# A hybrid decoder layer on eight cores: the first stage walked tile by tile, and the chunk loop of the state-space part in a new order on three engines

## The diff under test

In the first stage `walk` gets separate steps q(T, g), k(T) and v(t) and mixes them tile by tile with attention, transposes, normalisation and z. The q weights come raw in one DMA, k and v in a second, dt in a third; DVE then brings q's into its layout with two copies. Tiles 2 and 3 of x and the bf16 constants are loaded ahead of the f32 constants; the transposed tiles from 8 on are copied by ACT; POOL issues `wz` behind tile 8. Below is TensorE's order in the first stage from the first k on, before:

The core of the diff, first stage and TensorE's chunk loop:

```diff
-def walk(hn, ht, qkv, blk, z, samp):
+def walk(hn, ht, q, k, v, blk, z, samp):
...
     hn(0)
     hn(1)
-    for t in range(4):
-        hn(t + 2)
...
-    qkv(0)
-    for t in range(4, 8):
...
-    for i in range(4):
-        hn(10 + i)
-        blk(i)
...
+    ht(0)
+    hn(2)
...
+    k(0)
+    v(0)
+    v(1)
+    hn(4)
+    v(2)
+    v(3)
+    ht(4)
+    hn(5)
+    q(0, 0)
+    q(0, 1)
+    ht(5)
+    hn(6)
+    q(0, 2)
+    ht(6)
+    hn(7)
+    q(0, 3)
+    ht(7)
+    hn(8)
+    for T in range(1, 4):
+        for p in range(4):
+            q(T, p)
+            if p == 1:
+                k(T)
+            v(4 * T + p)
+            blk(4 * T - 4 + p)
+            if 4 * T + 4 + p < NTL:
+                ht(4 * T + 4 + p)
+            if 4 * T + 5 + p < NTL:
+                hn(4 * T + 5 + p)
+            if T >= 2:
+                z(4 * T - 8 + p)
+    for g in range(4):
+        q(4, g)
...
+    v(16)
     for i in range(4):
         blk(12 + i)
+        samp(i)
...
         load_x(1)
+        e.dma_start(out=cb, in_=cstb).then_inc(*consts_b.up("b"))
+        load_x(2)
+        load_x(3)
         e.dma_start(out=cf, in_=cstf).then_inc(*consts.up("f"))
-        for t in range(2, NTL):
+        for t in range(4, NTL):
             load_x(t)
...
         def ht(t):
+            if t >= 8:
+                rows = rows_of(t)
+                act.wait_ge(filled, "h", t)
+                e.copy(out=hT[:, :, t * 128:t * 128 + rows],
+                       in_=bbank("h", t)[:, :].rearrange("p (a b) -> p a b", a=8)[:, :, 0:rows]).then_inc(*hkept_a.up(t))
...
+        def k(T):
+            if T == 0:
+                act.wait_ge(consts, "f")
+                e.activation(out=sinkexp, in_=cf[:, C_SINKS:C_SINKS + 4], func=AF.Exp).then_inc(*sink_ready.up("exp"))
+                e.activation(out=sinkrow, in_=cf[:, C_SINKROW:C_SINKROW + 8], func=AF.Exp).then_inc(*sink_ready.up("row"))
+                e.activation(out=a_neg, in_=cf[:, C_HV + 16:C_HV + 32], func=AF.Exp).then_inc(*aexp_ready.up("exp"))
+            keep_k(act, True, e.copy, T)
...
         def ht(t):
+            if t < 8:
+                dve.wait_ge(filled, "h", t)
+                e.tensor_copy(out=hT[:, :, t * 128:(t + 1) * 128],
+                              in_=bbank("h", t)[:, :].rearrange("p (a b) -> p a b", a=8)).then_inc(*hkept_d.up(t))
...
+        def k(T):
+            if T == 0:
+                dve.wait_ge(wqkv_in, "dt")
+                for kv in range(2):
+                    e.tensor_copy(out=wq[:, :, :, kv * 64:(kv + 1) * 64],
+                                  in_=wq_raw[:, :, kv * 256:(kv + 1) * 256].rearrange("p k (g d) -> p k g d", g=4)).then_inc(*wq_set.up(kv))
+            keep_k(dve, False, e.tensor_copy, T)
...
         e.memset(neghalf, -0.5).then_inc(*half_ready.up("set"))
-        e.dma_start(out=wk, in_=w_in[:, 512:640].rearrange("(kc p) n -> p kc n", p=128)).then_inc(*wqk_in.up("k"))
-        wsrc = w_in[:, 0:512].rearrange("(kc p) (kv g d) -> p kc kv g d", p=128, kv=2, g=4)
-        for g in range(4):
-            for kv in range(2):
-                e.dma_start(out=wq[:, :, g, kv * 64:(kv + 1) * 64], in_=wsrc[:, :, kv, g, :]).then_inc(*wqk_in.up(g, kv))
-        e.dma_start(out=wv[:, :, 0:128], in_=w_in[:, 640:768].rearrange("(kc p) n -> p kc n", p=128)).then_inc(*wv_in.up("v"))
-        e.dma_start(out=wv[:, :, 128:144], in_=w_in[:, 3328:3344].rearrange("(kc p) n -> p kc n", p=128)).then_inc(*wv_in.up("dt"))
+        e.dma_start(out=wq_raw, in_=w_in[:, 0:512].rearrange("(kc p) n -> p kc n", p=128)).then_inc(*wqkv_in.up("q"))
+        e.dma_start(out=wkv[:, :, 0:256], in_=w_in[:, 512:768].rearrange("(kc p) n -> p kc n", p=128)).then_inc(*wqkv_in.up("kv"))
+        e.dma_start(out=wkv[:, :, 256:272], in_=w_in[:, 3328:3344].rearrange("(kc p) n -> p kc n", p=128)).then_inc(*wqkv_in.up("dt"))
...
-        e.memset(vcpad[:, :, :, :], 0.0).then_inc(*padded.up("cache"))
-        for t in range(4, 12):
+        for t in range(4, 9):
             h(t)
         e.dma_start(out=wz, in_=w_in[:, 768:1792].rearrange("(kc p) n -> p kc n", p=128)).then_inc(*wz_in.up("wz"))
-        for t in range(12, 16):
+        for t in range(9, 16):
             h(t)
+        pool.wait_ge(wq_set, 1)
+        e.memset(vcpad[:, :, :, :], 0.0).then_inc(*padded.up("cache"))
         e.dma_start(out=ckb, in_=ck.rearrange("s t c -> t s c")).then_inc(*ck_in.up("ck"))
...
+        turn_h0(0)
         for ci in CH:
             ydiag(ci)
             yoff(ci)
+            if ci:
+                turn_m(ci - 1)
             if pair_of(ci, 0):
                 conv_proj(*pair_of(ci, 0))
-            if ci:
-                turn_m(ci - 1)
-            if ci < 16:
-                segs(ci + 1)
-            if pair_of(ci, 0):
-                conv_mm(*pair_of(ci, 0))
             if ci < 16:
                 turn_x(ci + 1)
                 states(ci)
+            if pair_of(ci, 0):
+                conv_mm(*pair_of(ci, 0))
             if pair_of(ci, 1):
                 conv_proj(*pair_of(ci, 1))
             if ci < 16:
-                turn_h0(ci)
+                segs(ci + 1)
+                sample_state(ci)
             if pair_of(ci, 1):
                 conv_mm(*pair_of(ci, 1))
             if pair_of(ci, 2):
                 conv_proj(*pair_of(ci, 2))
-            if ci < 16:
-                sample_state(ci)
+            if ci < 15:
+                turn_h0(ci + 1)
             if pair_of(ci, 2):
                 conv_mm(*pair_of(ci, 2))
             if ci == 13:
                 raw_rows("rs")
             if ci == 15:
                 raw_rows("rp")
-            if ci == 16:
-                turn_m(ci)
-            if ci == 15:
                 for half in range(2):
                     wait_bank(pe, "hf", half)
                     pe.wait_ge(h_set, 15, half)
                     for a in range(4):
                         i = e.transpose(out=bank("hf", half)[:, a * 128:(a + 1) * 128], in_=hst[:, half * 512 + a * 128:half * 512 + (a + 1) * 128], identity=idf)
                     i.then_inc(*hf_tr.up(half))
+            if ci == 16:
+                turn_m(ci)
```

ACT's, DVE's and POOL's chunk loop:

```diff
 for ci in CH:
+    if ci:
+        keep_m(ci - 1)
     if pair_of(ci, 0):
         raw(*pair_of(ci, 0))
-    if ci:
-        keep_m(ci - 1)
     if ci < 16:
-        exps(ci + 1)
+        keep_cb(ci + 1)
     squares(ci)
     if pair_of(ci, 0):
         silu(*pair_of(ci, 0))
-    if ci < 16:
-        keep_cb(ci + 1)
     if pair_of(ci, 1):
         raw(*pair_of(ci, 1))
+    if ci < 16:
+        exps(ci + 1)
+    if pair_of(ci, 1):
+        silu(*pair_of(ci, 1))
+    if pair_of(ci, 2):
+        raw(*pair_of(ci, 2))
     if ci < 16:
         act.wait_ge(h_set, ci, 1)
         act.wait_ge(yoff_mm, ci, 1)
         e.copy(out=hst_bf, in_=hst).then_inc(*hbf_set.up(ci))
-        keep_h0T(ci)
-    if pair_of(ci, 1):
-        silu(*pair_of(ci, 1))
+    if ci < 15:
+        keep_h0T(ci + 1)
     if pair_of(ci, 2):
-        raw(*pair_of(ci, 2))
         silu(*pair_of(ci, 2))
...
+def decay_state(ci):
+    if ci:
+        dve.wait_ge(hbf_set, ci - 1)
+        dve.wait_ge(h_set, ci - 1, 1)
+    else:
+        dve.wait_ge(zeroed, "hst_bf")
+    dve.wait_ge(cu_exp, 1)
+    e.tensor_tensor(out=heads(hst, 16), in0=heads(hst, 16), in1=Eall[:, 2, ci * 16:(ci + 1) * 16].unsqueeze(2).to_broadcast([128, 16, 64]),
+                    op=ALU.mult).then_inc(*h_dec.up(ci))
...
 for ci in CH:
+    if pair_of(ci, 0):
+        head(*pair_of(ci, 0))
     if ci < 16:
         seq_rows(ci)
-    outputs(ci)
+        decay_state(ci)
+    y_state(ci, 0)
+    if ci and pair_of(ci - 1, 2):
+        tail(*pair_of(ci - 1, 2))
+    y_diag(ci, 0)
+    y_state(ci, 1)
+    y_diag(ci, 1)
+    if pair_of(ci, 0):
+        tail(*pair_of(ci, 0))
+    y_gate(ci, 0)
+    if pair_of(ci, 1):
+        head(*pair_of(ci, 1))
+    y_gate(ci, 1)
     if ci < 16:
-        if pair_of(ci, 0):
-            tail(*pair_of(ci, 0))
+        add_state(ci, 0)
         dt_x(ci + 1)
-        add_state(ci)
-        if pair_of(ci, 2):
-            head(*pair_of(ci, 2))
-        weights(ci + 1)
-        if pair_of(ci, 1):
-            tail(*pair_of(ci, 1))
+        add_state(ci, 1)
         if ci < 15:
             decay_x(ci + 1)
+    if pair_of(ci, 2):
+        head(*pair_of(ci, 2))
     scaled(ci)
     if ci < 16:
-        add_sample(ci)
+        add_sample(ci, 0)
+        weights(ci + 1, 0)
+        weights(ci + 1, 1)
+        add_sample(ci, 1)
+    if pair_of(ci, 1):
+        tail(*pair_of(ci, 1))
...
 pool.wait_ge(zeroed, "hst_bf")
+load_h0b(1)
 for ci in CH:
-    if ci < 16:
-        if ci:
-            pool.wait_ge(hbf_set, ci - 1)
-            pool.wait_ge(h_set, ci - 1, 1)
-        pool.wait_ge(cu_exp, 1)
-        e.tensor_tensor(out=heads(hst, 16), in0=heads(hst, 16), in1=Eall[:, 2, ci * 16:(ci + 1) * 16].unsqueeze(2).to_broadcast([128, 16, 64]),
-                        op=ALU.mult).then_inc(*h_dec.up(ci))
     rstd(ci)
-    if ci < 15:
-        load_h0b(ci + 1)
```

(2 more changed lines are left out.)

306 lines of the change are left out of this document (142 added, 164 removed).

## The program it belongs to

```python
def layer(x):                                  # 8 prompts x 2048 tokens, 128 samples x 4 tokens
    h = rmsnorm(x)
    q, k, v, z, xBC, dt, gates = split(h @ w_in)      # 1024 -> 5392
    a = sliding_window_attention(q, k, v, window=128, sinks)     # 8 heads, 2 kv heads
    xBC = silu(causal_conv(xBC, width=4))             # 1536 channels
    # state-space part, 16 heads of 64, state 128, in chunks of 128 tokens:
    #   y_diag = ((C B^T) * exp(segsum(dt*A))) @ (x*dt)
    #   y_off  = exp(cumsum(dt*A)) * (C @ state)
    #   state  = exp(sum(dt*A)) * state + B^T @ (decay * x * dt)
    m = rmsnorm((y_diag + y_off + D*x) * silu(z))
    x = x + sigmoid gates merge (a @ w_a, m @ w_m)
    return x + relu(rmsnorm(x) @ w_up)**2 @ w_down    # 1024 -> 4096 -> 1024
```

## Baseline

| what | us |
|---|---|
| median of 3 runs | 1364.65 (1364.38 to 1366.09) |
| the profiled execution's own time | 1360.28 |
| its span on the slowest core, core 5 (cores 1347.8 to 1358.7) | 1358.7 |
| first stage | 0 to 225.73 |
| preparation of the second stage | 225.73 to 285.31 |
| chunk 0 | 285.31 to 309.51 |
| chunks 1 to 12 | 309.51 to 522.64 |
| chunks 13 to 16 and what is left of the stage | 522.64 to 592.05 |
| last stage | 592.05 to 1358.7 |

### Profiler output for the unedited kernel

How to read it: one execution, slowest core, us unless ns; L and a number is a source line. 1 busy time by engine, 2 the same in 40 slices (tenths; PEclk the granted TensorE clock), 3 DMA queues, 4 the chain that set the end, 5 groups by cost and what they waited for, 6 DMA issues and landing times.

```text
span 1358.7 us, 24509 instructions; the slowest of 8 cores (1347.8 to 1358.7 us)
## 1 busy us (share of the span) xinstructions
PE 1199.8 (88%) x8044; PEld 652.4 (48%) x8044; DVE 656.4 (48%) x1169; ACT 502.0 (37%) x931; POOL 390.9 (29%) x493
## 2 busy tenths in 40 slices
PE   1779898868888887779999989999999999999995
PEld 0344545746666664334444445444444444444432
DVE  2457464247887887722222236343434344343356
ACT  2245354647777775422222225411121211111243
POOL 6117501002222223122332121323242332323342
PEclk9879799989999998789999999999999999999998
DMA  9459612103444448462440054503030320303023
GB/s 195 105 101 121 117 48 68 33 18 78 95 95 94 95 91 122 100 86 48 55 55 21 27 99 142 125 1 63 1 63 1 62 45 19 63 1 63 1 109 148
DMA packets 114255, 97.59 MB, mean 72 GB/s; under 512 B 38803, under 2 KB 95507, under 8 KB 114102
## 3 DMA queue, kind: packets, MB, share of 16 engines
q0 software_dynamic: 64592, 38.31, 21.8%
q1 hardware_dynamic: 49542, 57.73, 14.1%
HBM read 111.72 MB, written 24.43 MB: 100 GB/s over the span
## 4 chain that ended last, share of the span: by engine, by line
PE 52%; issue 1%; DVE 1%; DMA 1%; ACT 1%; POOL 0%; POOLq 0%; ACTq 0%; DVEq 0%; SPq 0%
PE bank L1981 17%; PE bank L2000 16%; PE bank L1922 4%; PE bank L1937 4%; PE bank L1932 4%; PE bank L1963 4%; PE bank L1927 2%; DMA arena<-xin 1%; DVE arena L2138 1%; PE bank L1950 1%; ACT arena L2076 0%; ACT arena L2048 0%; DVE arena L2101 0%; POOL arena L1888 0%; DVE arena L2124 0%
## 5 line engine op out<-in xcount | busy, mean ns | idle before, releaser
L2138 DVE TENSOR_TENSOR arena<-arena,bank 128x512 f32<-128x512 f32 (+1 forms) x272 | 185.3, 686 | 275.0 <-PE bank L2000 273.0
L1981 PE MATMUL bank<-arena 128*128 128x512 bf16 (+1 forms) x1280 | 237.1, 342 | 10.0 <-ACT arena L2048 10.0
L2000 PE MATMUL bank<-arena 128*128 128x512 bf16 (+1 forms) x1088 | 242.5, 380 | 0.5 <-DVE arena L2138 0.5
L2167 POOL TENSOR_TENSOR arena<-arena 128x512 bf16<-128x512 bf16 (+1 forms) x160 | 141.5, 889 | 281.4 <-ACT arena L2048 281.4
L2048 ACT ACTIVATE arena<-bank 128x512 bf16<-128x512 f32 (+1 forms) x160 | 83.2, 522 | 352.7 <-PE bank L1981 348.6
L1981 PEld LDWEIGHTS bank<-arena 128*128 128x128 bf16 x1280 | 108.8, 98 | 134.7 <-issue 14.6
L2000 PEld LDWEIGHTS bank<-arena 128*128 128x128 bf16 (+1 forms) x1088 | 106.8, 99 | 128.2 <-issue 5.4
L1218 PE MATMUL bank<-arena 128*128 128x256 bf16 x768 | 97.8, 284 | 5.5 <-PEq L408 4.2
L1218 PEld LDWEIGHTS bank<-arena 128*128 128x128 bf16 x768 | 77.0, 102 | 24.0 <-issue 9.1
L2174 POOL TENSOR_TENSOR arena<-arena 128x512 bf16<-128x512 f32 (+1 forms) x40 | 42.7, 1075 | 147.8 <-DVE arena L2091 114.4
L1229 PE MATMUL bank<-arena 128*128 128x256 bf16 x384 | 50.0, 272 | 31.8 <-ACT arena L1460 28.9
(11 more groups left out here) (225 smaller groups left out, 1785.6 us busy)
## 6 DMA issues: line engine op xcount, KB each, us to landing
arena<-xin SPq DMA_DIRECT2D x32, 512.0 KB, 5.5
arena<-sssm SPq DMA_DIRECT2D x16, 512.0 KB, 5.4
nss<-arena SPq DMA_DIRECT2D x16, 512.0 KB, 3.6
arena<-w_up POOLq DMA_DIRECT2D x8, 1024.0 KB, 8.9
arena<-w_down POOLq DMA_DIRECT2D x8, 1024.0 KB, 13.0
yout<-arena SPq DMA_DIRECT2D x16, 512.0 KB, 2.6
gzd<-arena SPq DMA_DIRECT2D x16, 256.0 KB, 2.2
arena<-sssm POOLq DMA_DIRECT2D x16, 256.0 KB, 4.7
```

What stands on the lines that cost most here:

```text
L1981: i = e.matmul(banks[6 + f % 2][:, 0:n], lhsT=wup[p % 2][:, kc, f * 128:(f + 1) * 128], rhs=hT[:, kc, c0:c0 + n], start=(kc == 0), stop=(k ...
L2000: i = e.matmul(banks[2 + m % 4][0:rows, :], lhsT=upT[k % 2][:, f, j0:j0 + rows], rhs=wdn[p % 2][:, f, half * 512:(half + 1) * 512], start= ...
L2138: e.tensor_tensor(out=x1[0:rows, t, hs], in0=x1[0:rows, t, hs], in1=banks[2 + m % 4][0:rows, :], op=ALU.add).then_inc(*x1_add.up(p, t, half))
L2167: e.tensor_tensor(out=upT[k % 2][:, f, 0:n], in0=rl[f % 2][:, 0:n], in1=rl[f % 2][:, 0:n], op=ALU.mult).then_inc(*up_set.up(k, f))
```

## A guess before measuring

TensorE bounds, apart from waits, a late first-stage start and low clock. First stage −27, chunk 0 −5.6, chunks 1 to 12 −19, chunks 13 to 16 −8: −59.6 from 1360.28 gives 1300.7, plus 4.4 for the median: 1305; range 1283 to 1338.

## On the chip

New time over old: 0.9714, so faster.

The changed kernel takes 1324.88 us (median of 4 runs, 1322.04 to 1327.14), the kernel before 1364.52 beside it; the ratio is 0.9714, with an interval of 0.9684 to 0.9743. It is faster by 2.9%, as forecast in direction; the forecast of 1305 asked for half as much again. All run times given here are medians of executions in which neither die's cores fell to a clearly lower clock. The profiled execution took 1322.04 us, 38.2 less than that of before, where the sum said 59.6.

What follows compares the result with a forecast made beforehand.

Steps and rivals of the forecast that it cites:

- The chunk: Chunks 1 to 12: each falls from 17.37 to 15.9 us, 19 less over twelve; bounds 0 and −27.
- The second step's wait: Chunk loop: TensorE's 1.92 us wait per chunk for the bf16 copy `raw` goes, covered by `segs` and sample matmuls.
- Rival 1: Chunk stays at 17.4 us: another 1.5 us wait, behind DVE's row, replaces that for `raw`; 1324 us, chance 0.15.
- Rival 3: POOL's `rstd` waits out DVE's decay or `decay_x`, 1.2 us a chunk, 14 in all; 1319 us, chance 0.06.
- Rival 5: Slower: short pieces with short waits keep TensorE at its lower clock, +90 us in mixed steps and chunks; 1395, chance 0.05.
- the mixed steps: First stage, second group: four steps of 6.0 us, bound by the square, scaling, transposes and copy round; 24 against 29.32.
- Chunk 0: First chunk: the 6.3 us wait for SP's rows moves behind other work; −5.6 us, bounds 0 and −8.
- The first stage: Earlier second group (12 us), four shorter steps (5) and the rest (9 or 10): −27 us, bounds −10 and −38.
- with x beside them I put the first k at 27: First stage's start: at `wz`'s rate the weights take 15.5 us; first k at 27 instead of 37.07, bounds 20 and 40.
- Rival 2: First stage gains little, −10 instead of −27 us: weights land as late as now, `wz` late; 1322, chance 0.12.
- the rest: First stage from the third group on: half of 20 us of idle time and low clock goes, 9 or 10 us.
- Chunks 13 to 16: Chunks without convolution: 13.3 us of waits for transposed sample states go, 5 come back; −8 us, bounds 0 and −15.

Runs made afterwards that it cites:

- tail: Changed kernel with the last stage's weight loads behind chunk 15, and ScalarE issuing half the row loads of chunks 15 and 16: 1316.21 us.
- The third copy's experiment: Changed kernel with ScalarE's bf16 copy of the third projection put ahead of the second silu: 1341.30 us.
- the run with three edits: Changed kernel with x from tile 4 held until weights land, sample state loaded between row loads, last stage's weights behind chunk 14: 1313.59 us.

## Looking back

### Why the prediction was right and wrong

*The chunk, right in its waits.* −20.2 against −19. The second step's wait went entirely; the third's is 0.64 where 0.8 was taken. The decay (1.23 for 1.2) and the scaling (1.40 for 1.40) cost what the rows of other instructions had said. No wait for SyncE's rows stands in chunks 1 to 12, as its round of 15 us is shorter than the chunk. Rival 1's wait for VectorE's row came only small: TensorE waits 4.1 us in twelve chunks for the outputs, 7.0 at most on a core of the run called "tail". The third copy's experiment shows how near it was: ScalarE's state copy, 2.1 us later, costs 1.5 us in each chunk. Some of the agreement is luck. TensorE's idle time in the twelve chunks fell by 15.3 us, and 4.9 came from its busy time (185.31 to 180.42), at a granted clock of 1.00 instead of 0.98, which the sum had not counted. And the prediction's own rows give 17.37 − 15.87 = 1.5 for a chunk and 18 for twelve, where it wrote 1.6 and 19. Rival 3 did not show: `rstd` on POOL takes 0.19 and 0.71 in a chunk as before. Rival 5 is refuted by the clock, 1.00 in the chunks and 0.96 in the mixed steps of the first stage, where the old stretch had 0.73; shorter pieces with shorter waits ran almost wholly at the upper level.

*Chunk 0, near by two causes.* −6.4 against −5.6. The wait for the rows fell from 6.3 to 0.6 us as forecast, but 1.5 for VectorE's outputs came in. Of the −6.4, 1.8 are TensorE's busy time, at a clock of 1.00 instead of 0.86, which the forecast had only in its bound.

*The first stage, direction right, the start mis-sized.* The step that failed is "with x beside them I put the first k at 27": it was 33.94. The rate was taken from one large load, beside which only about 1 MB of x moved; at the start x's 4.2 MB were named but not counted. The run with x held moved the first k by 7.9 us, to 26.09: four tiles of x, 2 MB, are what the 27 had left out. Rival 2's mechanism, weights that land as late as now, came: 30.2 us from issue to landing against 30.0, and "11420 packets are gone" was no reason against it. Its gain of 10 was too small, as the loads were issued sooner and the order of the steps did its part. From the first k to the second group it took 21.8 us (20 forecast), with the squares of tiles 4 to 7 standing behind k on ScalarE, the mixed steps 23.8 (24), the rest gave 6.7 (9.5). So 8.8 of the missing 11 us were lost before the second group, and the rest term gave the other 2.8. In that rest TensorE's idle time fell by only 1.0 us and its busy time by 5.7, at a clock of 0.93 instead of 0.91; the term had half of either. The stage's bounds do not come out of its own terms: weights at 40 with the steps' 5 give −5, not −10, and weights at 20 with all of the 20 give −45, not −38.

*Chunks 13 to 16, wrong in sign.* −8 forecast, +5.2 measured. The term has two halves. That the 13.3 us of waits for the transposed states would go held. The step that failed is "DVE and the loads are next, and I let 5 come back": 18.5 came back on these two cores, 16.4 by the means. The prediction had worked out SyncE's round of rows, 15 us, and compared it only with chunks of 15.9; a chunk without convolution can be as short as 12 to 13 us (chunk 14), so there the same round comes late, by 1.9 us in chunk 13 with the weight loads away and by 2.25 in chunk 15. And it did not follow what is issued when the last convolution step ends: five loads of the last stage's weights, 1.8 MB, which the old order issued just after `segs` had its rows and the new one just before. Another 1.7 us are TensorE's busy time at the low clock. From 72.1 us in the mean the run with later weights comes down to 68.5, which is the weight loads moved by themselves, and the run with split rows and still later weights to 64.3, which is both. How much of the 64.3 against the 61 that the forecast had is still of this kind was not parted.

The misses are 11.2 and 13.2 us, less 2.0 that chunk 0 and the chunks did better, less 1.0 in the stages that were taken as unchanged: 21.4, the difference between 59.6 and 38.2.

### What to carry to other kernels

When a round of loads is compared with a loop, compare it with the shortest turn of that loop, and look at what the loop's last turn sets free on the other queues: a burst of weights is cheap only until something small and urgent is issued beside it. For a start that waits for loads, count all bytes on the queues up to that point, and hold back those that are not yet wanted; putting the wanted ones first was worth less. Before an instruction is moved ahead on an engine, look at what fills its wait now: a table load that lay in that wait comes out behind it, and the next in the row pays.

### What the runs showed of the hardware

A VectorE copy of six columns took 1.88 us beside a POOL product and ended with it (0.16 elsewhere in the chunk). A 512 KB load whose median landing is 5.7 us in chunks 1 to 12 took 17.0 behind five weight loads of 1.8 MB in all. Small row loads, of which the last landed 1.2 us after its issue in chunk 15 (527.5 to 528.7 in the changed kernel), took 7.2 beside those weights in chunk 13 (485.4 to 492.6), and 6.6 in the run with three edits. ScalarE spends 0.8 us on the issue of each small load (8 in 6.64 and in 6.19), SyncE 0.69 (16 in 10.96), and ScalarE's own work stands behind it. In the run with the third copy ahead, ScalarE stood 2.12 us for that copy's input, and the table load behind the copy began only when the copy had ended (357.18 and 357.19): the load was not done in the wait. At the start, 1.61 MB of weights landed 30 us after their issue both as 11420 packets and as 3120, and 22.4 us with four tiles of x held back.
